# One rounding and one remainder instruction per weight unit in a two-layer transformer trunk

**Profiler page.** One profiled execution on the slowest core, in us unless ns is written; L12 is line 12 of the kernel. 1 busy time (PEld: TensorE's weight loads), 2 busy tenths in 40 slices (PEclk: granted clock), 3 DMA queues, 4 the chain that ended last, 5 costly groups with the idle time before them and its releaser, 6 DMA issues.

```text
span 2203.0 us, 33745 instructions
## 1 busy us (share of the span) xinstructions
PE 1971.4 (89%) x11678; PEld 1716.6 (78%) x11678; DVE 1558.2 (71%) x2419; ACT 1044.3 (47%) x2377; POOL 132.1 (6%) x221
## 2 busy tenths in 40 slices
PE   3199978779999999999899999747999999999998
PEld 2078865657799999997678777636789999998787
DVE  4968752776778888887786777587676777777554
ACT  1145525674444544556334555336454545555443
POOL 2110000000010000000001000000000000000000
PEclk9689979799999999999998999759989999999999
DMA  8959965456577888875884989455657767775565
GB/s 326 416 200 328 328 239 181 153 172 209 174 262 259 267 273 272 266 272 161 287 306 142 332 291 326 151 178 192 226 181 239 228 221 241 224 220 168 177 191 181
DMA packets 201182, 521.10 MB, mean 237 GB/s; under 512 B 15313, under 2 KB 29138, under 8 KB 176242
## 3 DMA queue, kind: packets, MB, share of 16 engines
q1 hardware_dynamic: 170946, 316.13, 45.3%
q0 software_dynamic: 28032, 201.44, 24.5%
q10 hardware_dynamic: 2096, 2.12, 0.3%
HBM read 517.52 MB, written 2.12 MB: 236 GB/s over the span
## 4 chain that ended last, share of the span: by engine, by line
PE 72%; DVE 11%; DMA 10%; ACT 3%; issue 3%; SPq 0%; POOL 0%; DVEq 0%; POOLq 0%; ACTq 0%
PE ps L773 11%; PE ps L775 11%; PE ps L774 11%; PE ps L831 10%; PE ps L830 10%; PE ps L832 10%; DVE acc L1336 5%; DMA ring<-in_ffn_w_up 2%; DVE ring_lo L1402 2%; DMA ring<-in_od_w_in 2%; PE ps L888 2%; DMA first_ring<-in_ada_w 2%; PE ps L640 2%; DMA ring<-in_ffn_w_down 1%; PE ps L880 1%
## 5 line engine op out<-in xcount | busy, mean ns | idle before, releaser
L1402 DVE TENSOR_TENSOR ring_lo<-ring,ring_hi 128x512 fp32r<-128x512 f32 (+1 forms) x1152 | 728.2, 678 | 417.0 <-ACT ring_hi L985 415.4
L985 ACT ACTIVATE ring_hi<-ring 128x512 fp32r<-128x512 f32 (+1 forms) x1152 | 653.7, 616 | 734.4 <-DMA ring<-in_ffn_w_up 274.9
L831 PE MATMUL ps<-hT_lo,ring_hi 128*128 128x256 f32 x2048 | 583.4, 285 | 0.0
L830 PE MATMUL ps<-hT_hi,ring_hi 128*128 128x256 f32 x2048 | 573.5, 280 | 5.6 <-DVE ring_lo L1402 5.1
L832 PE MATMUL ps<-hT_hi,ring_lo 128*128 128x256 f32 x2048 | 572.3, 279 | 0.0
L830 PEld LDWEIGHTS ps<-hT_hi,ring_hi 128*128 128x128 f32 x2048 | 385.0, 188 | 9.8 <-DVE ring_lo L1402 8.0
L831 PEld LDWEIGHTS ps<-hT_lo,ring_hi 128*128 128x128 f32 x2048 | 385.1, 188 | 0.0
L832 PEld LDWEIGHTS ps<-hT_hi,ring_lo 128*128 128x128 f32 x2048 | 384.4, 188 | 0.0
L773 PE MATMUL ps<-ring_hi,hT_hi 128*128 128x512 f32 (+2 forms) x768 | 302.7, 394 | 25.1 <-DVE ring_lo L1402 14.5
L774 PE MATMUL ps<-ring_lo,hT_hi 128*128 128x512 f32 (+2 forms) x768 | 301.7, 393 | 0.0
L775 PE MATMUL ps<-ring_hi,hT_lo 128*128 128x512 f32 (+2 forms) x768 | 300.9, 392 | 0.0
(11 more groups left out here) (202 smaller groups left out, 1723.5 us busy)
## 6 DMA issues: line engine op xcount, KB each, us to landing
aring<-in_ada_w POOLq DMA_DIRECT2D x176, 1024.0 KB, 6.0
ring<-in_ffn_w_up SPq DMA_DIRECT2D x256, 512.0 KB, 3.8
ring<-in_ffn_w_down SPq DMA_DIRECT2D x128, 512.0 KB, 3.7
ring<-in_od_w_in SPq DMA_DIRECT2D x64, 512.0 KB, 4.8
ring<-in_ev_w_in SPq DMA_DIRECT2D x48, 512.0 KB, 4.7
first_ring<-in_ada_w POOLq DMA_DIRECT2D x16, 1024.0 KB, 6.9
ring<-in_ev_w_out SPq DMA_DIRECT2D x32, 512.0 KB, 3.7
ring<-in_od_w_out SPq DMA_DIRECT2D x32, 512.0 KB, 4.0
```

The costliest lines, as they stand in the source:

```text
L830: nc.tensor.matmul(o, hi, hT_hi[:, kt, :], start=start, stop=False, skip_group_check=True)
L831: nc.tensor.matmul(o, hi, hT_lo[:, kt, :], start=False, stop=False, skip_group_check=True)
L985: ins = nc.scalar.activation(out_, in_, f, **kw)
L1402: put(v.tensor_tensor(ring_lo[:, g, part], ring[:, g, part], ring_hi[:, g, part].bitcast(F32), ALU.subtract), lo_ok)
```

**Old kernel.**

| what | value |
| --- | --- |
| time, median of 3 runs | 2207.84 us (2199.27 to 2211.33) |
| span of the profiled execution | 2203.0 us |
| PE busy | 1971.4 us, 89% of the span |
| DVE busy | 1558.2 us, 71% |
| ACT busy | 1044.3 us, 47% |
| DMA | 521.10 MB, mean 237 GB/s |
| mean granted TensorE clock | 0.937 of full speed |

**Task.**

```python
def ada_modulate(c, w, b):
    m = jax.nn.silu(c) @ w + b            # w: (2048, 6144), a single row c
    ...
def conv_ffn(h, w_up, conv_w, conv_b, w_down):
    u = h @ w_up                          # (256, 2048) @ (2048, 8192)
    ...                                   # causal convolution of width 3, silu(gate) * val
    return (jax.nn.silu(gate) * val) @ w_down
def reference(x, c, ...):
    for i in range(DEPTH):
        shift, scale, gate = ada_modulate(c, ada_w[i, 0], ada_b[i, 0])
        h = rms_norm(x, norm_g[i, 0]) * (1.0 + scale) + shift
        mix = ...                         # h @ w_in, attention, o @ w_out
        x = x + gate * mix
        shift, scale, gate = ada_modulate(c, ada_w[i, 1], ada_b[i, 1])
        h = rms_norm(x, norm_g[i, 1]) * (1.0 + scale) + shift
        x = x + gate * conv_ffn(h, ffn_w_up[i], ffn_conv_w[i], ffn_conv_b[i], ffn_w_down[i])
    return x
```

**Patch.** Rounding a unit becomes one 128x1024 instruction on ScalarE, the remainder one 128x1024 instruction on VectorE. Each gives one signal per unit, and TensorE waits once per unit, ahead of its first half. The loop counters that hold these signals are divided by two; loads, slots, matmuls and their order stay.

```diff
-    def nth(name, u, k):
-        return UK * (PLAN[name] + u - SKIPPED[name]) + k + 1
+    def nth(name, u):
+        return PLAN[name] + u - SKIPPED[name] + 1
...
+                    pe.wait_ge(lo_ok.handle, extra + nth(name, first + u))
                     for k in range(UK):
                         start, stop = u == 0 and k == 0, u == units - 1 and k == UK - 1
-                        pe.wait_ge(lo_ok.handle, extra * UK + nth(name, first + u, k))
                         for t in range(ST):
...
+                                pe.wait_ge(lo_ok.handle, i * 32 + nth(name, at))
                                 for k in range(UK):
-                                    pe.wait_ge(lo_ok.handle, i * (32 * UK) + nth(name, at, k))
                                     for q in range(4):
...
                 act.wait_ge(landed[g % RING], extra * 4 + 16 * (g // RING + 1))
-                for k in range(UK):
-                    part = slice(k * w // UK, (k + 1) * w // UK)
-                    run(hi_ok, ring_hi[:, g % RING, part], ring[:, g % RING, part], ACT.Copy)
+                run(hi_ok, ring_hi[:, g % RING, 0:w], ring[:, g % RING, 0:w], ACT.Copy)
...
                 g = (PLAN[name] + u) % RING
-                for k in range(UK):
-                    part = slice(k * w // UK, (k + 1) * w // UK)
-                    dve.wait_ge(hi_ok.handle, extra * UK + nth(name, u, k))
-                    put(v.tensor_tensor(ring_lo[:, g, part], ring[:, g, part], ring_hi[:, g, part].bitcast(F32), ALU.subtract), lo_ok)
+                dve.wait_ge(hi_ok.handle, extra + nth(name, u))
+                put(v.tensor_tensor(ring_lo[:, g, 0:w], ring[:, g, 0:w], ring_hi[:, g, 0:w].bitcast(F32), ALU.subtract), lo_ok)
```

More of the change, by code:

```diff
@@ L1067, in proj @@
                 highs(name, 8 + AHEAD, 16)
-                with lane.loop(1, pairs, {hi_ok: 16 * UK, proj_out: 2, sq: 16}, hi_ok) as i:
+                with lane.loop(1, pairs, {hi_ok: 16, proj_out: 2, sq: 16}, hi_ok) as i:
                     highs(name, 0, AHEAD, i * 16)
@@ L1289, in up @@
                 one_pass(0)
-                with lane.loop(1, 4, {hi_ok: 32 * UK, up_conv: 8, up_silu: 8}, hi_ok) as i:
+                with lane.loop(1, 4, {hi_ok: 32, up_conv: 8, up_silu: 8}, hi_ok) as i:
                     one_pass(i)
@@ L1498, in in_proj @@
                 one_pass(0)
-                with lane.loop(1, pairs, {dve_s: 2, lo_ok: 16 * UK, ada_used: per}, ada_used) as i:
+                with lane.loop(1, pairs, {dve_s: 2, lo_ok: 16, ada_used: per}, ada_used) as i:
                     one_pass(i)
@@ L1759, in up @@
                 one_pass(0)
-                with lane.loop(1, 4, {dve_s: (2 if n < 3 else 1) + 8 * 3, cw_ok: 4, gconv: 8, up_pair: 8, lo_ok: 32 * UK, ada_used: per}, lo_ok) as i:
+                with lane.loop(1, 4, {dve_s: (2 if n < 3 else 1) + 8 * 3, cw_ok: 4, gconv: 8, up_pair: 8, lo_ok: 32, ada_used: per}, lo_ok) as i:
                     one_pass(i)
```

**Estimate beforehand.** TensorE was taken to work almost without pause, except when weights land late. Its 39 stops growing by 0.93 us gave 36 us, taken as 28 us net (1.3%) after absorption and new stops: 2236 us, between 2211 and 2262 us.

**After the run.** The edit cost 2.4% of the run time.

The changed kernel takes 2263.27 us (median of 4 runs, 2254.1 to 2271.92) against 2209.59 us before (4 runs): ratio 1.0239, 95% interval 1.0207 to 1.0271. It is 54 us slower, outside the forecast range, and about twice the forecast loss.

A forecast was written before the change was run, and what follows sets the result against it.

The forecast's parts named there:

- instructions of 1.22 us on VectorE and 1.05 us on ScalarE: Remainder and rounding of a unit: estimated times of one 1024-column instruction, from the 80-column and 512-column tiles.
- 0.93 us of added delay: From a late unit's landing to its readiness for TensorE: 2.27 us instead of 1.34 us, as the halves no longer overlap.
- the time saved on both engines: Per unit, VectorE 1.22 instead of 1.37 us, ScalarE 1.05 instead of 1.23 us; perhaps 2 to 4 us returns.
- 39 stops grow by 0.93 us each: TensorE's stops for a remainder, 29.7 us in all before the change, each lengthen by the added delay: 36 us.
- what is absorbed: At TensorE's stops: some absorb each other, and an `ada_w` row in front of some hides the longer rounding; no separate size.
- the new stops: At TensorE: units that were ready less than 0.93 us early become stops; no separate size.
- The rival: TensorE's stops come from VectorE's backlog, so they shrink, ending near 2200 us; chance of faster by over 0.5%: 0.11.

**Why the prediction was right on the cause and wrong on the size.**

The main cause: the change serializes rounding and remainder, so that a unit is ready for TensorE 2.34 us after it lands instead of 1.38 us, and TensorE, which has only the ring's other three units in hand, stops 86 times for a remainder instead of 39, for 67.9 us in all instead of 29.7 us. The kernel went from 2209.59 to 2263.27 us. The delay alone is enough: with the old 128x512 instructions and only TensorE's wait moved to the end of the unit, the kernel took 2257.35 us, 47 us (33 to 52 us by the interval) of the change's 54 us. And it costs mostly where loads run late: with the `ada_w` loads cut from 1 MB to 64 KB, the change cost 12.9 us (2171.16 against 2158.27 us).

Point by point:

- Forecast: instructions of 1.22 us on VectorE and 1.05 us on ScalarE, and 0.93 us of added delay. Measured: medians 1224 and 1060 ns, and 0.96 us (the median from landing to the end of the remainder that TensorE waits for first, 1.38 to 2.34 us, worked out from both traces over the units behind the first four of each projection). Right. The Trainium skill, page "VectorE: DVE Perf Modes", section "The TRN2 errata — SBUF-src ops pay a fixed extra latency per instruction", gives (N+151)/0.96 ns for an fp32 tensor_tensor add, checked there at 512 and 2048 elements; for this subtraction of 1024 columns that is an estimate of 1224 ns, and the trace agrees with 1224 ns.
- Forecast: the time saved on both engines gives back only 2 to 4 us. VectorE's busy time fell by 38.1 us and ScalarE's by 53.3 us, and the time still rose by 54 us. Neither engine's total was the limit. Right in kind; how much came back was not measured by itself.
- Forecast: 39 stops grow by 0.93 us each, 36 us, and what is absorbed outweighs the new stops, 28 us net. This is the step that failed. Compared unit by unit between the two traces, 28 stops stand at the same unit in both and grew by 0.34 us each, 9.4 us together; 11 are gone, with 8.4 us; 58 are new, with 37.1 us. So the absorption was real, but the new stops were the main term and not a correction, and TensorE's waits for remainders grew by 38.2 us. That this is near the 36 us before deductions is luck. The traces of the three partial changes (the wait, the rounding or the remainder alone) show the same shape: 40 to 66 new stops, 11 to 14 gone.
- Left out of the sum, and the larger part of the miss: a stop costs more than the wait. TensorE's busy time for the same 11,678 matmuls grew by 18.7 us, which with the waits makes 56.9 us beside a span that grew by 55.8 us. Of the some 28 us that the forecast lacked, this term is 18.7 us and the longer waits are 10 us. Part of the 18.7 us is the restart: in the kernel before, the first 512-column matmul after a stop took 0.50 us where others took 0.39 us, and the next started 0.34 us later instead of 0.23 us. Another part is clock: in the first input projection the granted clock fell from 1.00 to 0.97 of full speed. Summed over TensorE's busy stretches, the time lost to a granted clock below full went from 81.7 to 90.7 us, so by this estimate from both traces about half of the 18.7 us is clock.
- The rival, VectorE's backlog instead of late landings, in which case the shorter totals would have won some 8 us: not borne out. With the `ada_w` loads cut and VectorE's work left as it was, the stops of the kernel before fell from 39 to 7; VectorE's own waits for `ada_w` loads fell too, from 9.8 to 0.9 us, and were not tested apart. With the rounding alone in one instruction the kernel lost 23 us for 0.43 us of delay (by the same traces' median), with the remainder alone 62 us for 1.05 us. By the medians the loss follows the delay in order, and not the number of long instructions. The rows do take part in the stops: in 19 of the 39 before and 44 of the 86 after, an `ada_w` row ran between the start of the unit's rounding and the start of its remainder; but that share did not change.

What stays open: how the new stops came about one by one. In the trace of before, each unit's margin is the time from the end of its first remainder to the start that TensorE's rhythm would have allowed. With matmuls starting 0.23 us apart, and 0.12 us in the FFN's first half, 49 of 544 units (all but the first four of each projection) had none and 75 more had less than 0.96 us, so there was more to lose than 39 stops. But only 21 of these 75 became stops, and 24 of the 58 new stops are at units that had more than 0.96 us. Loads also landed later after the change: at the 58 new stops the unit's load took 5.8 us at the median where it had taken 4.6 us, and the median of layer 0's input projection went from 4.7 to 5.2 us. Whether stops push loads into worse company, and so feed themselves, or whether this differs from execution to execution, was not isolated. Nor is it settled whether the loss is in proportion to the delay: it was 23 us at 0.43 us (rounding alone), 47 us at 0.60 us (the wait alone), 54 us at 0.96 us (the change) and 62 us at 1.05 us (remainder alone), with 95% intervals of 7 to 10 us to either side.

The Trainium skill, page "Perfetto Trace Analysis", section "Optimizing Scalar/DVE Operations", holds both sides: grouping into larger operations can help if the engine is saturated, and if the engine is not saturated but causes bubbles elsewhere, breaking instructions up may let work complete sooner. The traces agree with the second: before the change VectorE was at 71% and ScalarE at 47% of the span, and joining their halves added 47 stops on TensorE.

**What to carry to other kernels.**

Before joining two instructions between a load and its consumer, ask whether the producing engine is full or the consumer waits: one instruction saved 53.3 us of ScalarE's and 38.1 us of VectorE's busy time here, but hands over only when all of it is done. A delay is not priced by today's stops alone: look at the units with little margin, above all where other transfers make loads late, and add what a stop costs behind the wait (18.7 us of slower matmuls here beside 38.2 us of longer waits). The margins tell that stops will come, not how many: here 21 of the 75 units with some margin but less than the delay became stops, and 24 with more. The cheapest test of such a change is to move only the consumer's wait to the end of the unit and leave the instructions alone.

**What the runs showed of the hardware.**

One stop can cost twice. In the changed kernel's first input projection VectorE sat idle for 2.95 us until the load of an `ada_w` row landed and then worked off the row, in front of a remainder whose unit had already been rounded; in the kernel before, the stop at the same unit took 1.8 us. The timeline (start us, us, engine, line, then idle before it): TensorE stopped for 3.36 us, and soon after it had restarted its matmuls took 0.63 us, and started 0.43 us apart instead of 0.23 us.

```profile
139.94 2.35 DVE L1334 SCALAR_TENSOR_TENSOR acc<-aring,cs_now,acc 128x2048 f32<-128x2048 f32 x1 [2.95 <-DMA aring<-in_ada_w]
142.21 1.22 DVE L1398 TENSOR_TENSOR ring_lo<-ring,ring_hi 128x1024 fp32r<-128x1024 f32 x1
...
143.57 0.47 PE L773 MATMUL ps<-ring_hi,hT_hi 128*128 128x512 f32 x1 [3.36 <-DVE ring_lo L1398]
...
145.30 0.63 PE L773 MATMUL ps<-ring_hi,hT_hi 128*128 128x512 f32 x1
145.73 0.63 PE L774 MATMUL ps<-ring_lo,hT_hi 128*128 128x512 f32 x1
...
148.46 0.39 PE L775 MATMUL ps<-ring_hi,hT_lo 128*128 128x512 f32 x1
```

The windows beside it (window, its length, busy us and instructions of TensorE's matmuls and weight loads, VectorE, ScalarE and GpSimd, granted clock, DMA share, GB/s) show the granted clock: 0.50, the 1.2 GHz level, from 144.7 to 148.1 us, and full on both sides.

```profile
141.20:144.70 3.50, 1.13 (x5) 0.98 (x6) 2.45 (x3) 1.15 (x2) 0.53 (x1) 1.00 1.01 395
144.70:148.10 3.40, 3.40 (x10) 2.62 (x9) 3.30 (x3) 2.02 (x2) 0.00 (x0) 0.50 0.90 364
148.10:151.50 3.40, 3.40 (x16) 2.74 (x16) 2.42 (x2) 0.00 (x0) 0.53 (x1) 1.00 0.70 181
```

Ten matmuls ran in 3.4 us where sixteen ran in the next 3.4 us, so the lower clock cost some six matmuls (1.4 us at 0.23 us each) on top of the 3.36 us. In the whole trace of the changed kernel, seven stretches of lower clock begin within 1.2 us of the restart after a stop of 1.98 to 4.03 us at a weight unit; in the trace of before there are two. Most stops, the shorter ones above all, have no such stretch behind them.

Joining also saves less than the two durations suggest. On the chain of before two 128x512 remainders back to back took 1.30 us, not twice 0.684 us, since the second starts before the first is recorded as ended:

```profile
1573.01 1.30 DVE ring_lo L1402 x2
```

One 128x1024 takes 1.22 us. The saving is 0.08 us per unit, about half of the 0.15 us that the prediction had worked out from the durations.
